# Summing the adaLN gate's weight blocks: one VectorE operation in the fifth slot in place of two GpSimd operations at the turn's end

## The edit

The two GpSimd operations become one `scalar_tensor_tensor` of VectorE, in slot 4 (the fifth) of each turn with an inversion, between that slot's step of the inversion and its step of the chain; the semaphore `gate_acc` counts one a block instead of two.

```diff
+            GATE_SLOT = 4
@@ SyncE
                     def load_gate(k):
                         if k:
-                            sp.wait_ge(S["gate_acc"], 2 * k)
+                            sp.wait_ge(S["gate_acc"], k)
                         sp.dma_start(gtan[:, 0:D], a["wgate"][k]).then_inc(S["gate_w"], 16)
@@ ScalarE, own()
-                                act.wait_ge(S["gate_acc"], 2 * KT)
+                                act.wait_ge(S["gate_acc"], KT)
@@ GpSimd
-                    def gate_rows(k):
-                        pool.wait_ge(S["gate_w"], 16 * (k + 1))
-                        if k:
-                            pool.wait_ge(S["gate_acc"], 2 * k)
-                        pool.tensor_scalar(gtan[:, 0:D], gtan[:, 0:D], cG[:, k:k + 1], None, ALU.mult).then_inc(S["gate_acc"], 1)
-                        pool.wait_ge(S["gate_acc"], 2 * k + 1)
-                        tt(gateB[:, :], gateB[:, :], gtan[:, 0:D], ALU.add).then_inc(S["gate_acc"], 1)
@@
                             own_decay(t)
-                            gate_rows(b)
                             query_squares(b)
                             scalings(t)
                         else:
 
                             if b < HEADS:
-                                gate_rows(b)
                                 query_squares(b)
@@ VectorE
+                    def gate_rows(k):
+
+                        dve.wait_ge(S["gate_w"], 16 * (k + 1))
+                        if k:
+                            dve.wait_ge(S["gate_acc"], k)
+                        dve.scalar_tensor_tensor(gateB[:, :], gtan[:, 0:D], cG[:, k:k + 1], gateB[:, :], ALU.mult, ALU.add).then_inc(S["gate_acc"], 1)
@@ the slots of a turn
                             if t == TURNS - 1:
                                 done_heads(s)
+                            if b < HEADS and s == GATE_SLOT:
+                                gate_rows(b)
                             if c >= 0:
                                 chain(c, s + 1)
```

## What the kernel has to compute

```python
mod = c @ w_ada + b_ada
shift, scale, gate = jnp.split(mod, 3, axis=-1)
h = rmsnorm(x) * (1.0 + scale) + shift
qkv, z_a, beta_in, a_in, u_s5, z_b, gate_a, gate_b = jnp.split(h @ w_in, split_idx, axis=-1)
y_a = deltanet_branch(...)     # 8 heads: conv on q/k/v, chunked delta rule, gated norm
y_b = s5_branch(...)
merged = sigmoid(gate_a) * y_a + sigmoid(gate_b) * y_b
x = x + gate * (merged @ w_out)
return rmsnorm(x) * final_norm_w
```

## Where the time went without the edit

| | |
|---|---|
| two timed runs, median | 745.68 us (732.44 and 758.92) |
| profiled execution | 731.67 us |
| span of its slowest core (core 2) | 729.9 us (the cores: 716.6 to 729.9) |
| PE busy | 624.7 us, 86% |
| DVE busy | 492.7 us, 68% |
| ACT busy | 262.4 us, 36% |
| POOL busy | 198.6 us, 27% |
| mean granted clock of that core | 0.936 |

### One profiled run, no edit

The page is one execution under the profiler, slowest core; times in us unless marked ns, Lnnn a source line. Parts: engine busy times, 40 slices in busy tenths (PEclk is TensorE's granted clock), DMA queues, the critical chain, the costliest instruction groups (busy, mean ns, idle before and its releaser), DMA issues. The chain is left out here.

```text
span 729.9 us, 9817 instructions; the slowest of 8 cores (716.6 to 729.9 us)
## 1 busy us (share of the span) xinstructions
PE 624.7 (86%) x3402; PEld 470.0 (64%) x3402; DVE 492.7 (68%) x1344; ACT 262.4 (36%) x644; POOL 198.6 (27%) x143
## 2 busy tenths in 40 slices
PE   1847799498867999899899899899898995999975
PEld 1423599475623788678778778778787784575531
DVE  1689899778322256868868868778788786575122
ACT  3535510222312445343543453354434423112110
POOL 1023493073001143232331431431424205101000
PEclk9978799799989999989989989999999998899997
DMA  8845200013162920050040120310500202557462
GB/s 254 267 145 167 97 30 0 1 22 59 26 194 100 304 74 1 1 145 1 2 144 1 51 96 1 105 41 1 145 1 14 73 2 94 185 154 253 156 226 91
DMA packets 23476, 67.92 MB, mean 93 GB/s; under 512 B 7425, under 2 KB 8257, under 8 KB 22402
## 3 DMA queue, kind: packets, MB, share of 16 engines
q1 hardware_dynamic: 21904, 63.57, 28.2%
q10 hardware_dynamic: 1522, 3.72, 1.5%
HBM read 65.28 MB, written 0.82 MB: 91 GB/s over the span
## 5 line engine op out<-in xcount | busy, mean ns | idle before, releaser
L168 PE MATMUL ps<-hH,wH 128*128 128x512 f32 (+1 forms) x320 | 136.9, 428 | 1.6 <-PEq L1001 1.4
L169 PE MATMUL ps<-hL,wH 128*128 128x512 f32 (+1 forms) x320 | 122.4, 383 | 0.0
L170 PE MATMUL ps<-hH,wL 128*128 128x512 f32 (+1 forms) x320 | 122.3, 382 | 0.0
L163 POOL TENSOR_TENSOR wL<-raw,wH 128x1024 fp32r<-128x1024 f32 x27 | 65.5, 2430 | 146.6 <-ACT wH L158 146.6
L1561 ACT ACTIVATE xs<-ps,cols 128x128 f32<-128x128 f32 x56 | 20.5, 367 | 148.8 <-PE ps L1414 148.7
L168 PEld LDWEIGHTS ps<-hH,wH 128*128 128x128 f32 x320 | 64.2, 201 | 11.1 <-issue 4.8
L170 PEld LDWEIGHTS ps<-hH,wL 128*128 128x128 f32 x320 | 63.8, 199 | 11.3
L169 PEld LDWEIGHTS ps<-hL,wH 128*128 128x128 f32 x320 | 64.4, 201 | 4.3
L1687 POOL TENSOR_TENSOR dec<-dec,cst 128x128 f32<-128x128 f32 x8 | 3.6, 454 | 141.2 <-ACT dec L1539 141.2
L1222 PE MATMUL ps<-raw,hO 128*128 128x512 f32 x60 | 33.2, 645 | 7.7 <-DMA raw<-in_w_dram 7.7
L1749 DVE SCALAR_TENSOR_TENSOR kc<-cin_k,cw,kc 128x1024 f32<-128x1024 f32 x24 | 30.8, 1282 | 13.0 <-ACT kc L1494 12.4
(11 more groups left out here) (402 smaller groups left out, 1411.9 us busy)
## 6 DMA issues: line engine op xcount, KB each, us to landing
raw<-in_w_dram SPq DMA_DIRECT2D x63, 512.0 KB, 7.5
wada<-in_wada_dram SPq DMA_DIRECT2D x8, 1024.0 KB, 7.2
rg<-g_scratch SPq DMA_DIRECT2D x8, 512.0 KB, 7.1
gtan<-in_wgate_dram SPq DMA_DIRECT2D x8, 512.0 KB, 5.2
xr<-in_x_dram ACTq DMA_DIRECT2D x5, 512.0 KB, 7.9
kc<-in_w_dram SPq DMA_DIRECT2D x4, 512.0 KB, 8.1
xr<-in_x_dram SPq DMA_DIRECT2D x3, 512.0 KB, 8.5
Y<-in_w_dram SPq DMA_DIRECT2D x2, 512.0 KB, 9.2
```

Of the source, the lines that this page charges most:

```text
L163: ins = eng.tensor_tensor(lo, raw_of(t), hi.bitcast(F32), ALU.subtract)
L168: pe.matmul(dst, lh, rh, start=first, stop=False)
L169: pe.matmul(dst, lh, rl, start=False, stop=False)
L170: return pe.matmul(dst, ll, rh, start=False, stop=last)
```

## Timing with the edit

Faster: a run takes 3.5% less time than it did.

The kernel after takes 707.51 us (median of 11 executions, 704.49 to 747.78) against 734.5 us before (10 executions, 729.08 to 758.92). The ratio is 0.9649, 95% interval 0.9604 to 0.9695: faster, by some 26 us.

A forecast was written before the change was run, and what follows sets the result against it. The prediction took TensorE to bound the kernel around the turn's end. From 731.7 us it took 9.1 for the stall and 2.5 for the clock, with the new operation at about nothing, giving 720 us, range 705 to 733.

The forecast's parts named there:

- The stall at the turn's end: Turn's end: GpSimd's addition costs VectorE about 2.2 us; without it TensorE's 1.3 us wait for vb goes, 7 turns, 9.1 us.
- The new operation is free in the fifth slot: Ahead of the fifth slot's state update: eight VectorE operations of 1.27 us fit a 2.04 us gap, costing about nothing.
- the gap would close: Fifth slot: if the clock stays up, VectorE's idle 2.04 us closes and the new operation is paid.
- The forecast of a full price: A slot after the fifth: the new operation costs its full length, VectorE being 2.66 us busy of 3.
- The clock: Behind the turn's end, at 0.50: a shorter pause may keep it up; 2.5 us of gain for all turns.
- The gate's and the decay's transfers start earlier, which relaxes only waits that cost nothing.: Loads of gate and decay: they start earlier, but the waits this relaxes cost nothing, so no gain was counted.
- The rival, slower at 743 us: Most turns lack the gap, GpSimd's weight split stretches the operation to 2.5 us, all paid: 11 us more; slower by over 2%: 0.04.

## Afterwards

### Why the prediction was right in direction and short in size

The prediction was 720 us, 1.6% under the profiled execution of before, with 0.58 on a change within 2% and 0.38 on faster; measured was 3.5% less, 707.51 us against 734.5, near the lower end of the range of 705 to 733. The main cause is the end of a stall: GpSimd's addition had held one VectorE operation for 2.1 us at each turn's end, and TensorE behind it. With the clock that fell behind the pause, this is some 19 of the 23.5 us by which the mean span of the cores fell. The forecast had the direction and the mechanism of the stall; it put the clock's part too small and the part of the late loads at nothing. Point by point:

**The stall at the turn's end: right, and the largest part.** The prediction read one VectorE operation of 2506 ns beside a median of 422 ns as stopped by GpSimd's addition of 2.50 us, and put 1.3 us of TensorE's wait a turn on it, 9.1 us in all. Measured: a turn at full clock went from 48.31 to 46.85 us, 1.46 us, 8.8 us in six turns, and 2.3 us in turn 1. This is the main cause of the outcome, directly and through the clock. It is shown in both directions: with the two GpSimd operations kept but moved to the turn's start the kernel took 709.78 us (before took 731.78 to 739.28 on that chip) and the same 46.85 us a turn; with them put back at the turn's end of the new kernel it took 748.26 us, 1.0157 of before. The prediction let 1.3 of 2.2 us count; measured was 1.46 of 2.1.

The Trainium skill, "SBUF — State Buffer", section "Who interferes with whom", says that a VectorE instruction with two SBUF inputs contends with a GpSimd instruction that reads SBUF, that the port pair they share is an exclusive lock, and, of VectorE's two-port modes, that whoever issues first has the pair for the whole instruction. For the addition the trace agrees: VectorE's operation ran from 412.21 to 414.71 us, the addition from 411.93 to 414.43. For GpSimd's scaling it does not: beside one of 2.94 us the VectorE operation ended after 1.23 us.

**The new operation is free in the fifth slot: right, for a gap that turned out to be steadier than thought.** The prediction held that the gap would close, and the operation be paid, once the clock stays up. That part was wrong: at full clock VectorE waits 1.62 us there without the operation, and 0.42 us with it. Moved to slot 10 the same operation cost 1.15 of its 1.28 us in each of turns 2 to 6. The forecast of a full price was made for the slot next to the fifth, which was not run.

**The clock: the mis-sized term.** The prediction put 2.5 us on it for all turns. The clock in turns 2 to 7 was worth some 7.5 us, mean of the cores. The prediction had one stretch at 0.50 of one core and no count of how often this comes; on all cores 25 of 48 turns took 49.9 or 51.5 us in place of 48.3. With the stall gone, none of 48 did. The prediction also set the new operation's price against this gain, and the gap above did not take it.

**The step that failed: "The gate's and the decay's transfers start earlier, which relaxes only waits that cost nothing."** It put the loads at nothing. Before, the load of the last gate block waited for GpSimd's addition and held all weight tiles of turn 8 behind it in SyncE's queue: TensorE waited 4.6 to 7.6 us on the eight cores, and its clock then stood at 0.57 for another 5.7 us on the slowest. In the new kernel that wait is under 1.1 us. With nothing changed but this load queued three tiles later, the kernel before took 0.9913 of its time, 6.3 us less (interval 0.9877 to 0.9949). The profiles before and after differ by 4.4 us behind the opening of turn 8. The prediction had read the waits of one stretch in the middle, and the wait stood in the page: "7.7 <-DMA raw<-in_w_dram" on TensorE's line 1222.

**The rival, slower at 743 us: no gap in most turns, and the new operation stretched to 2.5 us by GpSimd's weight split. It did not come.** The eight operations took 1277 to 1279 ns each on the slowest core. In the fifth slot they hardly meet the split: of 64 on all cores two did, in turn 1, and took 1.65 and 1.67 us.

What stays open: why the clock falls behind some of the equal pauses and not behind others. On the slowest core of before, TensorE was busy 3.66 of the 5 us ahead of one turn's opening and the clock fell; ahead of the next it was busy 3.67 of 5 us and the clock stayed. With VectorE held there by two scalings of GpSimd for 0.7 us in place of 2.1, the clock fell behind none of 48 turn ends. That the stall brings the falls on is shown, what decides each one is not. Open too is why a scaling, which ran for 2.94 us, held VectorE for only 0.8 us.

### What to carry to other kernels

An engine that is idle three quarters of the time can still be the costly one: look for a group whose longest is several times its median, and see what the other engines, GpSimd above all, do at that moment, from start to end. Before work is moved to another engine, try to move it in time on its own: here both gave the same turn of 46.85 us. And follow every semaphore that gates a DMA in an in-order queue down to the loads queued behind it, up to the last turn, where the next stage has other tiles to wait for.

### What the runs showed of the hardware

- A GpSimd tensor_tensor of 128x1024 (2.5 us) holds a VectorE tensor_tensor with both inputs in SBUF that starts behind it until it has ended: in 56 of 56 cases the VectorE operation, 0.42 us alone, ended 0.28 us behind the addition. Beside the same addition, VectorE's steps with an input in PSUM kept their 0.20 us.
- A GpSimd tensor_scalar of 128x1024 (2.85 to 2.94 us) stopped such an operation for 0.8 us only, when the scaling had started 0.25 us earlier. A VectorE scalar_tensor_tensor on two SBUF tensors that started 1.6 us into the scaling was not stopped at all, 1.22 us.
- It works the other way too: GpSimd's square of 128x128 took 1.33 us when it started within VectorE's scalar_tensor_tensor of 1.22 us, and 0.58 us when it did not.
- TensorE's clock fell from 2.4 to 1.2 GHz (1.00 to 0.50 granted) behind pauses of 0.95 and 1.30 us, 5 us apart, in 25 of 48 turns, for 1.6 or 3.2 us of loss each; transfers at 0.94 of the DMA engines' time in the same place left it at 1.00.
